# Block squares and memory squares added in chunks on GpSimd ahead of two sum matmuls

**Profiler page.** How to read it: one execution, slowest core, us unless ns; L and a number is a source line. 1 busy time by engine, 2 the same in 40 slices (tenths; PEclk the granted TensorE clock), 3 DMA queues, 4 the chain that set the end, 5 groups by cost and what they waited for, 6 DMA issues and landing times.

```text
span 645.9 us, 11402 instructions; the slowest of 8 cores (643.4 to 645.9 us)
## 1 busy us (share of the span) xinstructions
PE 622.0 (96%) x3719; PEld 290.3 (45%) x3719; DVE 329.2 (51%) x526; ACT 308.2 (48%) x534; POOL 104.4 (16%) x151
## 2 busy tenths in 40 slices
PE   7889999999999999999999999999999999999995
PEld 5434434444445545444444444444444444444442
DVE  6758676675244666554534333334444434444445
ACT  4697878663246667688673222221222221222224
POOL 7010001060002032100002111222122121212210
PEclk9999999999999999999999999999999999999999
DMA  8969606581663744397089902010040000411114
GB/s 244 321 203 142 219 1 101 96 130 42 151 137 87 159 120 96 68 160 141 1 128 154 109 1 81 19 65 33 35 163 33 0 33 34 162 66 66 59 40 162
DMA packets 23543, 65.63 MB, mean 102 GB/s; under 512 B 2624, under 2 KB 12096, under 8 KB 20544
## 3 DMA queue, kind: packets, MB, share of 16 engines
q0 software_dynamic: 8672, 26.74, 22.7%
q1 hardware_dynamic: 14672, 37.91, 20.6%
q10 hardware_dynamic: 144, 0.26, 0.1%
HBM read 71.07 MB, written 10.62 MB: 126 GB/s over the span
## 4 chain that ended last, share of the span: by engine, by line
PE 86%; ACT 5%; DMA 3%; issue 2%; DVE 1%; SPq 1%; ACTq 0%; DVEq 0%
PE psum L351 51%; PE psum L622 13%; PE psum L644 8%; ACT arena L784 4%; DMA arena<-win 3%; PE psum L557 2%; PE psum L461 1%; PE psum L468 1%; ACT L784 1%; PE psum L494 1%; DVE arena L1098 1%; PE psum L592 1%; PE psum L483 1%; PE psum L413 1%; PE psum L605 1%
## 5 line engine op out<-in xcount | busy, mean ns | idle before, releaser
L351 PE MATMUL psum<-arena 128*128 128x512 bf16 x1664 | 383.1, 379 | 4.3 <-ACT arena L784 3.5
L351 PEld LDWEIGHTS psum<-arena 128*128 128x128 bf16 x1664 | 159.9, 98 | 202.6 <-issue 16.2
L784 ACT ACTIVATE arena<-psum 128x512 bf16<-128x512 f32 (+1 forms) x260 | 144.7, 589 | 184.9 <-PE psum L351 166.9
L784 ACT ACTIVATE arena<-arena 128x512 f32<-128x512 f32 (+4 forms) x206 | 124.9, 630 | 121.6 <-DVE arena L1098 90.5
L1098 DVE TENSOR_TENSOR arena<-psum,arena 128x512 f32<-128x512 f32 (+3 forms) x143 | 103.8, 738 | 152.3 <-PE psum L622 57.7
L1098 DVE TENSOR_TENSOR arena<-arena 128x512 bf16<-128x512 f32 (+3 forms) x119 | 78.8, 672 | 51.3 <-ACT arena L784 41.2
L622 PE MATMUL psum<-arena 128*128 128x512 bf16 x384 | 98.5, 379 | 0.0
L1537 POOL TENSOR_TENSOR arena<-arena 128x512 f32<-128x512 f32 (+4 forms) x66 | 59.6, 908 | 135.9 <-DVE arena L1106 132.0
L1106 DVE SCALAR_TENSOR_TENSOR arena<-psum,arena 128x512 f32<-128x512 f32 (+2 forms) x52 | 37.0, 712 | 51.8 <-PE psum L622 43.8
L622 PEld LDWEIGHTS psum<-arena 128*128 128x128 bf16 x384 | 37.6, 98 | 45.3
L644 PE MATMUL psum<-arena 128*128 128x512 bf16 x256 | 57.4, 379 | 0.0
(11 more groups left out here) (73 smaller groups left out, 233.8 us busy)
## 6 DMA issues: line engine op xcount, KB each, us to landing
arena<-win POOLq DMA_DIRECT2D x11, 1024.0 KB, 16.5
arena<-taps SPq DMA_DIRECT2D x32, 271.8 KB, 5.4
arena<-xtok SPq DMA_DIRECT2D x16, 512.0 KB, 5.7
arena<-xm SPq DMA_DIRECT2D x15, 512.0 KB, 15.2
out<-arena POOLq DMA_DIRECT2D x12, 512.0 KB, 3.0
arena<-win SPq DMA_DIRECT2D x8, 512.0 KB, 17.4
arena<-wo POOLq DMA_DIRECT2D x3, 1024.0 KB, 22.1
taps<-arena SPq DMA_DIRECT2D x16, 136.0 KB, 3.3
```

Source lines behind the costliest of these rows:

```text
L351: ins = e.matmul(bank(b), lhsT=w[:, c, kc, :], rhs=src[:, kc, :], start=kc == 0, stop=kc == KC - 1)
L784: return e.activation(out=out, in_=in_, func=func, **kw)
```

**Timings so far.**

| what | before |
|---|---|
| median of 3 runs | 648.03 us (647.02 to 648.2) |
| span of the profiled execution, slowest core | 645.9 us (cores 643.4 to 645.9) |
| PE busy | 622.0 us, 96% of the span |
| DVE busy | 329.2 us, 51% |
| ACT busy | 308.2 us, 48% |
| POOL busy | 104.4 us, 16% |
| chain that ended last | PE 86%, ACT 5%, DMA 3%, issue 2% |

**Task.**

```
def rmsnorm(x, g):
    xf = x.astype(jnp.float32)
    y = xf * lax.rsqrt(jnp.mean(xf * xf, axis=-1, keepdims=True) + RMS_EPS)
    return (y * g.astype(jnp.float32)).astype(x.dtype)

h = rmsnorm(x, norm_g[l])
proj = h @ w_in[l]          # q, k, v, gates, conv, cross q, merge gates
...                         # attention in 128-query blocks; conv; merge
mem_n = rmsnorm(mem, mem_norm_g[l])
kv = mem_n @ w_mem_kv       # keys and values of the cross-attention
```

**Modification.** The squares of the fourth block are added on GpSimd before TensorE sees them: chunks 0 and 1 plus 2 and 3 into a float32 tile of two chunks, plus chunks 4 and 5, plus chunks 6 and 7 into a bfloat16 tile. `stats_unit(3)` then has two matmuls in place of eight. The memory's squares are added in the same tiles in two steps, and `mem_stats` has two matmuls of 256 columns in place of eight. ScalarE squares the four pieces of the fourth block earlier: two in B = 5 and two in B = 6, the latter ahead of that block's exponentials, instead of one in 5, one in 6 and two in 7. The semaphores `ident` and `E16` are folded into `ones`.

```diff
@@ -261,6 +261,8 @@
     sqx = [hT[1], hT[1], hT[2], hT[3]]
     sqh = A.view(hT_off + 2 * SLAB, [KC, HALO], BF)
     rm = rstd[0][:, 0:256]
+    part_acc = A.view(gX_off, [2, TG], F32)
+    part_sum = A.view(gX_off + 4096, [2, TG], BF)
 
     w_k_f = A.view(hT_off + 3 * SLAB, [KC, 128], F32)
     w_v_f = A.view(hT_off + 3 * SLAB + 4096, [KC, 128], F32)
@@ -359,10 +361,15 @@
             def stats_unit(bi, b):
 
                 banks.open(e, ("ss", bi), b, "rln", bi + 2)
-                for kc in range(KC):
-                    sq, at = SQ_AT(bi, kc)
-                    e.wait_ge(S(sq), at)
-                    ins = e.matmul(bank(b), lhsT=ones_bf, rhs=sqx[bi][:, kc, :], start=kc == 0, stop=kc == KC - 1)
+                if bi < 3:
+                    for kc in range(KC):
+                        sq, at = SQ_AT(bi, kc)
+                        e.wait_ge(S(sq), at)
+                        ins = e.matmul(bank(b), lhsT=ones_bf, rhs=sqx[bi][:, kc, :], start=kc == 0, stop=kc == KC - 1)
+                else:
+                    e.wait_ge(S("part"), 3)
+                    for k in range(2):
+                        ins = e.matmul(bank(b), lhsT=ones_bf, rhs=part_sum[:, k, :], start=k == 0, stop=k == 1)
                 ins.then_inc(S("bank%d" % b), 1)
 
             def raw_k_and_stats(bi, kb, sb):
@@ -443,7 +450,7 @@
             def scores(B):
                 tg, bl = B // 4, B % 4
                 if B == 0:
-                    e.wait_ge(S("ident"), 1)
+                    e.wait_ge(S("ones"), 2)
                     e.wait_ge(S("bias"), 1)
                     e.wait_ge(S("biasP"), 6)
                     e.wait_ge(S("khalo"), 1)
@@ -497,9 +504,9 @@
 
             def mem_stats():
                 b = banks.open(e, "mss", side(), "rmln", 1)
-                for kc in range(KC):
-                    e.wait_ge(S("sqm"), kc // 4 + 1)
-                    ins = e.matmul(bank(b, 0, 256), lhsT=ones_bf, rhs=memn[:, kc, :], start=kc == 0, stop=kc == KC - 1)
+                e.wait_ge(S("part"), 5)
+                for k in range(2):
+                    ins = e.matmul(bank(b, 0, 256), lhsT=ones_bf, rhs=part_sum[:, 0, k * 256:(k + 1) * 256], start=k == 0, stop=k == 1)
                 ins.then_inc(S("bank%d" % b), 1)
 
             def mem_k(hd):
@@ -986,15 +993,16 @@
                 n = tg + 1
                 if B > 4 and bl > 0:
                     inverse(B - 1)
+                if B == 6:
+                    piece_squares(3, 2)
+                    piece_squares(3, 3)
                 if bl < 3:
                     exps(B + 1)
                 if bl == 0:
                     ga_gates(tg)
-                if B in (5, 6):
-                    piece_squares(3, B - 5)
-                if B == 7:
-                    piece_squares(3, 2)
-                    piece_squares(3, 3)
+                if B == 5:
+                    piece_squares(3, 0)
+                    piece_squares(3, 1)
                 if B in (9, 10):
                     mem_squares(B - 9)
                 if bl == 3 and B < 15:
@@ -1539,6 +1547,26 @@
             def load(name, out, in_):
                 e.dma_start(out=out, in_=in_).then_inc(S(name), 16)
 
+            def block_parts():
+                sq = sqx[3]
+                e.wait_ge(S("sqA"), SQ_AT(3, 2)[1])
+                tt(part_acc, sq[:, 0:2, :], sq[:, 2:4, :], ALU.add).then_inc(S("part"), 1)
+                e.wait_ge(S("sqA"), SQ_AT(3, 4)[1])
+                e.wait_ge(S("part"), 1)
+                tt(part_acc, part_acc, sq[:, 4:6, :], ALU.add).then_inc(S("part"), 1)
+                e.wait_ge(S("sqA"), SQ_AT(3, 6)[1])
+                e.wait_ge(S("part"), 2)
+                tt(part_sum, part_acc, sq[:, 6:8, :], ALU.add).then_inc(S("part"), 1)
+
+            def memory_parts():
+                acc = part_acc.rearrange("p a (b c) -> p (a b) c", b=2)
+                out = part_sum[:, 0, :].rearrange("p (a b) -> p a b", a=2)
+                e.wait_ge(S("sqm"), 2)
+                tt(acc, memn[:, 0:4, :], memn[:, 4:8, :], ALU.add).then_inc(S("part"), 1)
+                e.wait_ge(S("part"), 4)
+                e.wait_ge(*banks.full(("ss", 3)))
+                tt(out, acc[:, 0:2, :], acc[:, 2:4, :], ALU.add).then_inc(S("part"), 1)
+
             def merge_add(n):
                 tg, c, i = order[n]
                 if i == 1:
@@ -1563,18 +1591,18 @@
             e.memset(ones_bf, 1.0).then_inc(S("ones"), 1)
             e.wait_ge(S("ones"), 1)
             e.affine_select(out=ident, in_=ones_bf, pattern=[[-1, 128]], compare_op=ALU.is_equal,
-                            fill=0.0, base=0, channel_multiplier=1).then_inc(S("ident"), 1)
-            e.wait_ge(S("ident"), 1)
+                            fill=0.0, base=0, channel_multiplier=1).then_inc(S("ones"), 1)
+            e.wait_ge(S("ones"), 2)
             lanes = ident.rearrange("p (a k) -> p a k", k=16)
             for n in range(1, 8):
-                tt(E16, lanes[:, 0, :] if n == 1 else E16, lanes[:, n, :], ALU.add).then_inc(S("E16"), 1)
-                e.wait_ge(S("E16"), n)
+                tt(E16, lanes[:, 0, :] if n == 1 else E16, lanes[:, n, :], ALU.add).then_inc(S("ones"), 1)
+                e.wait_ge(S("ones"), 2 + n)
             pairs = E16.rearrange("p (a q) -> p a q", q=2)
             for n in range(1, 8):
-                tt(E2, pairs[:, 0, :] if n == 1 else E2, pairs[:, n, :], ALU.add).then_inc(S("E16"), 1)
-                e.wait_ge(S("E16"), 7 + n)
+                tt(E2, pairs[:, 0, :] if n == 1 else E2, pairs[:, n, :], ALU.add).then_inc(S("ones"), 1)
+                e.wait_ge(S("ones"), 9 + n)
             e.tensor_scalar(out=onesm_ph.rearrange("p (a q) -> p a q", q=2), in0=E2.unsqueeze(1).to_broadcast([128, 64, 2]),
-                            scalar1=1.0 / 512.0, scalar2=None, op0=ALU.mult).then_inc(S("E16"), 1)
+                            scalar1=1.0 / 512.0, scalar2=None, op0=ALU.mult).then_inc(S("ones"), 1)
 
             e.wait_ge(S("table_step"), DISTANCE_STEPS)
             dm = dtmp[2]
@@ -1595,10 +1623,12 @@
             e.wait_ge(S("x2_3"), 16)
             load("wmemA", wmem_sb[:, :, 0:512], wmem_d[:, :, 0:512])
             load("wmemB", wmem_sb[:, :, 512:1024], wmem_d[:, :, 512:1024])
+            block_parts()
             e.wait_ge(S("h"), 32)
             load("w_ug", w_ug, win_d[3])
             load("w_ul", w_ul, win_d[2])
             load("w_gc", w_gc, win_d[4])
+            memory_parts()
             e.wait_ge(*banks.full(("ga", NTG - 1, 3)))
             load("w_qc", w_qc, win_d[5])
             load("w_gx", w_gx, win_d[6])
```

**Predicted.** TensorE, busy for 96% of the span, was taken to bound the kernel; 2.1 us saved less 0.2 to 0.4 given back left about 1.75, so 648.03 - 1.75 = 646.3 us, range 645.0 to 648.3.

**Outcome.** The edit cost 1.7% of the run time.

| what | before | after |
|---|---|---|
| median | 648.03 us (646.87 to 648.2) | 658.84 us (658.32 to 659.28) |
| ratio, 95% interval | | 1.0173 (1.0163 to 1.0184) |
| span of the profiled execution, slowest core | 645.9 us | 657.1 us (cores 652.9 to 657.1) |
| PE busy | 622.0 us, 96% | 624.9 us, 95% |
| DVE busy | 329.2 us | 340.5 us |

A forecast was written before the change was run, and what follows sets the result against it.

The forecast's parts named there:

- What the shorter sums are worth: Six fewer matmuls save 1.37 us at the fourth block's sums and about 0.75 at the memory's, together 2.1 us.
- That GpSimd's additions come in time: Additions end near 89.8 us for the fourth block and 118.2 for the memory, each 0.9 us before its sums.
- That they are off the path because they are on GpSimd: GpSimd's additions at both sums, 2.5 us per 1024 columns, were counted as off PE and hidden, narrowly.
- That TensorE's pace stays: Behind the exponentials at 94.07 to 96.1 us, PE sets the pace to the end.
- That nothing behind the sums changes: After 0.2 to 0.4 us given back at the exponentials, about 1.75 us of gain remain to the end.
- The strongest way to the other side: GpSimd's adds 1.5 times as long beside busy VectorE; PE waits 3 and 1 us; 650 us; slower by over 0.2%: 0.12.

**Why the prediction was wrong.**

The forecast was 646.3 us, 1.75 us faster; the kernel took 658.84 us, 10.8 us more than before. The main cause of the measured outcome is that VectorE's operations with two inputs in SBUF wait for GpSimd's compute instructions: with GpSimd's five additions left out, and all else of the change in place, the kernel took 645.48 us, 0.3% less than the kernel before. TensorE waited for VectorE's results, and behind two of the gaps it ran at half its clock.

- **What the shorter sums are worth: right.** The forecast put 2.1 us on twelve fewer matmuls and 1.75 us on the whole. The fourth block's sums fell from 1.90 to 0.61 us and the memory's from 1.05 to 0.38, together by 1.96 us, and with the additions left out the kernel gained 647.1 - 645.48 = 1.6 us (0.9 to 3.0 by the interval). ScalarE's new order cost nothing that can be seen there.
- **That GpSimd's additions come in time: right, with a duration that was too long.** 2.5 us were taken for 1024 columns, measured were 2.12. On the slowest core the last addition of the fourth block ended at 87.8 us; TensorE came to the sums at 89.60 in the kernel before and at 96.15 in this one.
- **That they are off the path because they are on GpSimd: this step failed.** GpSimd's work was called hidden because it takes no time of TensorE, and the sum held nothing for what it would slow down. Three operations of VectorE beside the three additions took 2.32, 2.34 and 2.60 us, where an addition of that kind takes some 0.4 us and the product 0.69 undisturbed. Those three feed TensorE directly: the sums of exponentials are operands of its next matmuls, and the casts behind them free its banks. TensorE waited 0.89 and 2.28 us. The Trainium skill, page "SBUF — State Buffer", section "Who interferes with whom", states that a VectorE instruction with two SBUF inputs contends with a GpSimd instruction that reads SBUF. The same page of the Trainium skill states, in the section "SBUF: two separate sides", that whichever of the two starts first gets the shared port pair for its whole instruction. The trace agrees, with 2.32 us for a VectorE addition that started 0.09 us behind a GpSimd addition of 2.12 us; on core 4, where the two started within 0.01 us, VectorE's took 0.41 us and GpSimd's 2.41.
- **That TensorE's pace stays: failed as a consequence.** Behind the idle time the granted clock was 0.50, the lower of its two levels (1.2 GHz), and 16 matmuls took 6.39 us, not 3.63. The first stretch lost 5.2 us net on this core, the slowest, with the shorter sums counted in, and 2.5 us on two cores whose clock did not fall there.
- **That nothing behind the sums changes: failed.** GpSimd's building of the convolution weights, which the diff leaves alone, held one VectorE addition for 7.22 us instead of 1.17, and this stretch lost 6.6 us. Moving that building ahead of two loads, so that VectorE's additions met only its last two products, gave 0.95% back (651.87 us). One memset of 0.10 us on GpSimd, 16 us ahead of the building and between loads of weights, added to the kernel before, already cost 1.0% (654.06 us); the same memset at the head of GpSimd's program cost nothing (648.46 us, ratio 1.0003). So the second half of the loss needs neither the length of the additions nor a read of SBUF, only a compute instruction in that place; and with the additions in place but no load between them and the building, VectorE's addition had its turn after one product (1.19 us). What in GpSimd or in the order of turns makes the difference stays open.
- **The strongest way to the other side was named the wrong way round.** It had GpSimd slowed beside a busy VectorE, with sums that come late, and 650 us. On the slowest core GpSimd's four long additions took 2.12 us each and only the fifth was held (1.54 us, where a product of its width took 1.04); VectorE was slowed, and the sums were never late.

What would have shown it ahead of the run: in the trace of the kernel before, VectorE's additions beside the building of the weights took 1.17 and 1.27 us, while others of the same shape took 0.75 us a pair; the price of running the two engines together stood there.

**What to carry to other kernels.**

Before work is moved to an idle GpSimd, look at what VectorE does at that time: each VectorE operation with two inputs in SBUF that starts behind a GpSimd addition is to be costed at the length of that addition, and if TensorE waits for it, the loss is TensorE's, with the lower clock behind the gap on top. Here some 2 us of matmuls were bought with 10.0 us of GpSimd additions (four of 2.12 and one of 1.54) that lay across such operations. Compare also the stretches behind the change, since an unchanged collision can turn out another way.

**What the runs showed of the hardware.**

- VectorE operations with one input in PSUM did not wait: two of them beside the building of the weights took 1.29 us together (kernel after, core 5, at 135.84 us, with the first product from 135.87) as they did elsewhere (1.28 us), while the two-SBUF addition behind them took 7.22 us.
- A VectorE addition can wait through seven GpSimd instructions in a row, not only through the one that runs when it comes (7.22 us beside products of 1.04 us each). The Trainium skill, page "SBUF — State Buffer", section "Summary: rules for kernel authors", has the second of the two to issue blocked until the first finishes; the wait measured here outlasted six further products. The measurement decides, and a turn between two GpSimd instructions is not assured.
- Whether such a turn is given depended on a compute instruction of GpSimd long before: 1.2 us of wait without, over 7 us with a memset of one element per partition 16 us earlier, on all eight cores. With three additions that ended 46 us and five loads ahead it was 7.16 us, and with additions ahead but no load between them and the products 1.19 us.
- Who starts first decides who is held: GpSimd additions of 1024 columns took 2.12 us when VectorE's came 0.09 us later, and 2.41 us when it came within 0.01 us (core 4).
